# Scan of a gated linear recurrence: products of two heads on halves of the rows, and exponents shared with GpSimd

## The chip, the cores and the metric

One core of one Trainium2 chip. The metric is the device time of one execution in microseconds. The kernel before has a median of 3609.92 us over three runs (3606.88 to 3610.23).

## The reference, cut to what matters

The reference runs two transformer-like stacks after each other on 512 tokens of width 1024, in float32. The change touches only the recurrent mixer of the last two layers. It has six heads of key and value width 64 and runs in both directions of the sequence:

```python
logf, k = log(max(f, tiny)), (1 - lb) * sigmoid(-z)     # f = lb + (1 - lb) * sigmoid(z)
bc = cumsum(logf)                                       # over the tokens
scores[t, s] = sum_k q[t, k] * k[s, k] * exp(bc[t, k] - bc[s, k])    # s <= t
o = scores @ v
```

The backward direction is the same on the flipped sequence, with its own k and logf, and the outputs are added. The recurrence is written in chunks there; the kernel computes the same sum over all 512 tokens as scores times values.

## The kernel before, in words

Two phases of kind "scan", one for each of the last two layers, do this work (`scan(i)` for each engine: PE from L1138, ACT from L1691, DVE from L2428, POOL from L2731). A scan has three blocks of two heads; keys and queries of a block lie on 128 partitions, head 0 on rows 0 to 63 and head 1 on rows 64 to 127. Each block has two units: forward (d = 0) and backward (d = 1), so six units, u = 0 to 5.

The 512 tokens are four tiles of 128. Scores between different tiles ("pairs") are products of queries and keys that are scaled to the tile ends (KF, QF, QX; the own tile's product KS x QR is there too, and is overwritten below where it isn't masked). Inside a tile the exponent of the decay must not be split at a far point, so a tile is halved seven times: at level m (64, 32, 1, 2, 4, 8, 16) queries of one half of each piece of 2m tokens meet keys of the other half, both scaled to the middle. The exponents of both sides for all seven levels of a unit stand in one half of WL, 7 x 512 columns; the halves alternate by unit.

The engines' work in a unit, in their order:
- DVE: `level_exponents(u + 1)`, 14 subtractions of 128x256 (L2447, L2448), two for each level; `weigh_ends(u + 1)` (L2458, L2459); `finish` of the block before (L2495); `merge` of this unit's levels 2 to 6, ten predicated copies out of PSUM into AM (L2489); `weigh_levels(u + 1)`, seven products with the keys (L2470).
- ACT: copies of the pairs out of PSUM (L1742), the scaled early part (L1798), copies of levels 0 and 1 (L1760), `outputs` of the block before in forward units (L1784), one exponential over 128x3584 (L1729), end queries (L1719), end decays (L1704 to L1708), and `squares` in backward units (L1771).
- POOL: `both_keys` in forward units (L2775); `queries(u)` (L2750): for each level four products of 64x128 that write the queries padded with zeros, head 0's in the upper rows and one half of the columns, head 1's in the lower rows and the other half; four memsets at the start of the scan make the zeros (L2793, L2794); then the early part is added to the residual (L2787) and `roots` gives the inverse roots of the outputs' norms (L2554, L2556).
- PE: pairs, first all of head 0 and then all of head 1, each with 64 rows, alternating between PSUM banks 0 and 1 (L1162); ten 512-column products of the output projection's early part (L1209), which belong to other work and fill the time; levels, four 128x128x128 products each, alternating between banks 2 and 3 (L1175); in backward units, once everything is merged, the own products, 32 of 128x128 by 128 columns (L1192), of which each head uses 64 columns; in forward units a transposition of the block before (L1228).

A float32 product of the program stands in the trace as two MATMUL instructions and two LDWEIGHTS. The order of the work is written out by hand in these functions. Engines meet at semaphores: `pair_ready` and `pair_taken`, `level_ready` and `level_taken` for PSUM, `query_ready` and `level_weighed` for operands, `level_diff` and `level_decay` around the exponential, `unit_ready` after the end queries.

## Time and profile before

| | us |
|---|---|
| median of three runs | 3609.92 |
| the profiled execution | 3608.73 |
| its span, first to last instruction | 3606.9 |
| PE busy in the span | 3403.3 |
| POOL busy in the span | 1523.8 |

The profile is of one execution. Engines are PE (TensorE matmul), PEld (its weight loads), DVE (VectorE), ACT (ScalarE), POOL (GpSimd) and SP (SyncE). A line such as L1175 is a line of the kernel before. In a timeline a row merges like instructions that follow each other: its start, its length, the count behind x, and in brackets how long the engine stood idle before it and which instruction released it. The granted clock of PE is given as a share of its full speed.

### The profile page before, as it was taken

The page shows a single profiled execution, that of the slowest core. Times are in us where ns is not written, and L with a number is a line of the kernel's source. Part 1 is how long each engine was busy: PE and PEld are TensorE (multiplying, and loading weights), DVE is VectorE, ACT ScalarE, POOL GpSimd, SP SyncE. Part 2 cuts the span into 40 slices and gives each one's busy share as a digit, 9 for nine tenths or more (in the row PEclk, how much of TensorE's full clock was granted, in tenths as well). Part 3 has the DMA queues.
Part 4 walks back from the last instruction along what each step waited for, and adds up shares of the span by engine and source line. Part 5 has one row for each costly group of instructions (what it writes and reads, how often), then busy time and mean ns, then how long its engine had stood idle before and what let it go on. Part 6 is the DMA issues. An engine that isn't in the chain of part 4 may idle for free. (4 is left out here: it accounts for less than half of the span.)

```text
span 3606.9 us, 44868 instructions
## 1 busy us (share of the span) xinstructions
PE 3403.3 (94%) x16256; PEld 2606.0 (72%) x16256; DVE 2147.2 (60%) x3611; ACT 976.5 (27%) x2253; POOL 1523.8 (42%) x1487
## 2 busy tenths in 40 slices
PE   8989999999999998999999988899999978899998
PEld 5665555555546966888888756588888856668887
DVE  7577646544442176455556688378864687545654
ACT  2166210001120054211122264322202335432211
POOL 1044322222321033544454448456645536645654
PEclk9999999999999999999999989999999998899999
DMA  7300223333321100244432200234442200022222
GB/s 247 128 1 7 94 99 120 114 111 119 115 72 47 48 1 13 100 164 160 161 109 82 68 12 9 67 135 160 159 146 95 89 26 15 10 74 89 86 88 82
DMA packets 91098, 317.69 MB, mean 88 GB/s; under 512 B 10816, under 2 KB 13152, under 8 KB 90880
## 3 DMA queue, kind: packets, MB, share of 16 engines
q1 hardware_dynamic: 64224, 218.34, 18.6%
q10 hardware_dynamic: 24768, 90.19, 6.8%
q0 software_dynamic: 1888, 6.29, 0.6%
q8 instruction: 133, 2.18, 0.2%
q14 instruction: 85, 0.70, 0.1%
HBM read 312.68 MB, written 2.10 MB: 87 GB/s over the span
## 5 line engine op out<-in xcount | busy, mean ns | idle before, releaser
L1242 PE MATMUL ps<-arena 128*128 128x256 f32 (+1 forms) x3744 | 951.6, 408 | 5.3 <-DVE arena L2181 5.2
L1242 PEld LDWEIGHTS ps<-arena 128*128 128x128 f32 x3744 | 710.6, 190 | 210.8 <-issue 7.9
L2604 POOL TENSOR_TENSOR arena<-ring,arena 128x512 f32<-128x512 f32 (+1 forms) x140 | 182.5, 1303 | 842.2 <-PE ps L1242 842.2
L1242 PE MATMUL ps<-arena,ring 128*128 128x256 f32 (+1 forms) x1968 | 506.4, 409 | 3.1 <-ACT arena L1551 3.1
L1242 PEld LDWEIGHTS ps<-arena,ring 128*128 128x128 f32 x1968 | 373.3, 190 | 114.6 <-ACT arena L1551 5.9
L1242 PE MATMUL ps<-hbuf,ring 128*128 128x256 f32 (+1 forms) x1696 | 432.8, 410 | 12.4 <-ACT hbuf L1658 10.9
L1242 PEld LDWEIGHTS ps<-hbuf,ring 128*128 128x128 f32 x1696 | 330.9, 196 | 96.9 <-issue 13.3
L2201 DVE TENSOR_TENSOR arena<-ps,arena 128x256 f32<-128x256 f32 (+1 forms) x180 | 80.1, 445 | 341.8 <-PE ps L1242 236.2
L611 PE MATMUL ps<-hbuf,ring 128*128 128x512 f32 x736 | 268.7, 528 | 4.3 <-ACT hbuf L1658 2.5
L2089 DVE CUSTOM_DVE_ANT_0 aring<-aring,csil,adab 128x1024 f32<-128x1024 f32 x176 | 261.3, 1506 | 1.8
L2206 DVE SCALAR_TENSOR_TENSOR resid<-ps,mod,resid 128x256 f32<-128x256 f32 (+2 forms) x296 | 137.4, 482 | 188.3 <-PE ps L1242 183.7
L2587 POOL TENSOR_TENSOR arena<-ring 128x512 f32<-128x512 f32 (+1 forms) x140 | 179.8, 1284 | 155.8 <-PE ps L1242 147.5
L611 PEld LDWEIGHTS ps<-hbuf,ring 128*128 128x128 f32 x736 | 142.0, 193 | 129.5 <-issue 119.6
L2206 DVE SCALAR_TENSOR_TENSOR resid<-arena,mod,resid 128x256 f32<-128x256 f32 (+1 forms) x168 | 109.7, 672 | 204.2 <-ACT arena L1551 200.9
L2598 POOL TENSOR_TENSOR arena<-ring 128x512 f32<-128x512 f32 (+1 forms) x140 | 220.6, 1575 | 0.0
L2656 POOL TENSOR_SCALAR arena<-arena,small 128x512 f32<-128x512 f32 (+2 forms) x144 | 102.7, 726 | 268.1 <-DVE small L1957 268.1
L1551 ACT ACTIVATE arena<-ps 128x256 f32<-128x256 f32 (+1 forms) x140 | 57.6, 411 | 533.9 <-PE ps L1242 533.9
L2593 POOL TENSOR_TENSOR arena<-arena,ring 128x512 f32<-128x512 f32 (+1 forms) x140 | 190.2, 1359 | 19.5 <-issue 0.9
L1544 ACT ACTIVATE arena<-ps 128x256 f32<-128x256 f32 (+1 forms) x168 | 68.2, 406 | 470.8 <-PE ps L1242 460.6
L1242 PE MATMUL ps<-hbuf,arena 128*128 128x256 f32 (+1 forms) x672 | 175.8, 404 | 0.0
L1242 PEld LDWEIGHTS ps<-hbuf,arena 128*128 128x128 f32 x672 | 127.7, 190 | 34.4
L2268 DVE SCALAR_TENSOR_TENSOR arena<-arena 128x512 f32<-128x512 f32 x88 | 141.7, 1610 | 3.1
(302 smaller groups left out, 5258.2 us busy)
## 6 DMA issues: line engine op xcount, KB each, us to landing
aring<-in_ada ACTq DMA_DIRECT2D x172, 512.0 KB, 4.7
ring<-in_mlp SPq DMA_DIRECT2D x128, 512.0 KB, 3.8
ring<-in_up SPq DMA_DIRECT2D x88, 512.0 KB, 3.3
ring<-in_in SPq DMA_DIRECT2D x56, 512.0 KB, 3.2
ring<-in_down SPq DMA_DIRECT2D x32, 512.0 KB, 3.5
ring<-in_odd_in SPq DMA_DIRECT2D x24, 512.0 KB, 3.2
arena<-in_ada SPq DMA_DIRECT2D x16, 512.0 KB, 13.8
ring<-in_out SPq DMA_DIRECT2D x16, 512.0 KB, 3.2
```

The lines of the kernel that those rows point to most:

```text
L611: mm = nc.tensor.matmul(slot[:, lo:hi], ring[:, c % RING, k, :], src[:, kt, lo:hi], start=kt == k0, stop=kt == k0 + nkt - 1)
L1242: return nc.tensor.matmul(ps[:, bank, 0:p.tw], w, x, start=start, stop=stop, skip_group_check=True)
L1544: nc.scalar.activation(second_sum(i, n)[:, 0:tw], ps[:, XB[n % 2], 0:tw], ACT.Copy).then_inc(quick_act, 1)
L2089: nc.vector.tensor_tensor_reduce(wt, wt, csil[:, 0, :], 1.0, adab[:, layer, nb:nb + 1], ALU.mult, ALU.add, mod[:, layer, nb, 0:1]).then_in ...
L2201: return nc.vector.tensor_tensor(home(p, half, lo, lo + tw), turned_view(p, product), turned_view(p, kept), ALU.add)
L2206: x = nc.vector.scalar_tensor_tensor(out=X[:, blk, a_:b_], in0=src[:, a_ - lo:b_ - lo], scalar=mod[:, layer, p.gate + blk, s_:s_ + 1], in1 ...
L2268: nc.vector.scalar_tensor_tensor(out=v, in0=u[:, 2:S + 2], scalar=CFW[:, blk, 2:3], in1=v, op0=ALU.mult, op1=ALU.add).then_inc(conv_out, 1)
L2587: nc.gpsimd.tensor_tensor(s[0], f1[:, 0:h], f1[:, h:2 * h], ALU.add).then_inc(wsum_ready, 1)
L2593: nc.gpsimd.tensor_tensor(s[1], s[0], f0[:, 0:h], ALU.subtract).then_inc(wsum_ready, 1)
L2598: nc.gpsimd.tensor_tensor(s[2], f0[:, 0:h], f1[:, 0:h], ALU.subtract).then_inc(wsum_ready, 1)
L2604: nc.gpsimd.tensor_tensor(s[3], f0[:, h:2 * h], s[1], ALU.subtract).then_inc(wsum_ready, 1)
L2656: nc.gpsimd.tensor_scalar(v, v, small[:, 12 + i % 4:13 + i % 4], 1.0, ALU.mult, ALU.mult).then_inc(pair_scaled, 1)
```

## The change

The change has four parts.

Queries: one product of 128x256 for each level in place of four of 64x128, without padding; the memsets go, and the buffer has 16 places instead of 8. Exponents: of the two subtractions of a level the second moves from DVE to POOL, which makes those of unit u + 1 ahead of `queries(u)`, after a wait for the levels of unit u - 1; the exponential waits for both. Products: pairs alternate between the two heads' row halves; a level becomes eight products with 64 rows and 64 columns, also alternating; pairs and levels share the banks 0 to 3, two banks (one for each head) for a place, places alternating. Own products: each head multiplies only its own 64 columns of the values. On POOL the third early part is added after the first queries.

```diff
--- before.py
+++ after.py
@@ -407,8 +407,8 @@
 def level_queries(v):
-    k = v % 8
-    return (X, H)[k // 4][:, 2 * (k % 4):2 * (k % 4) + 2, S:T]
+    k = v % 16
+    return (X, H)[k // 8][:, k % 8, S:T]
 def own_values(hx):
@@ -497,6 +497,7 @@
+level_diff_pool = sem("level_diff_pool")
@@ -859,7 +860,18 @@
 def pair_index(blk, d, hx, j):
-    return 14 * blk + 8 * d + (4 - d) * hx + j - d
+    return 14 * blk + 8 * d + 2 * (j - d) + hx
+def pair_place(blk, d, j):
+    return 21 * blk + 11 * d + j - d
+def level_place(v):
+    return 21 * (v // 14) + 11 * (v // 7 % 2) + 4 - v // 7 % 2 + v % 7
+def scan_bank(place, hx):
+    return 2 * (place % 2) + hx
 def s_slot(i):
@@ -1137,6 +1149,16 @@
     def scan(i):
...
+        def place_free(place):
+            blk, k = place // 21, place % 21
+            d, k = k // 11, k % 11
+            if k < 4 - d:
+                pe.wait_ge(pair_taken, pair_index(blk, d, 1, k + d) + 1)
+            else:
+                pe.wait_ge(level_taken, 14 * blk + 7 * d + k - 3 + d)
@@ -1145,22 +1167,23 @@
-                for hx in range(2):
-                    rows = slice(64 * hx, 64 * hx + 64)
-                    for j in range(d, 4):
-                        r = pair_index(blk, d, hx, j)
-                        if r >= 2:
-                            pe.wait_ge(pair_taken, r - 1)
-                        for t in (range(j, 4) if d == 0 else range(j)):
+                for j in range(d, 4):
+                    place = pair_place(blk, d, j)
+                    if place >= 2:
+                        place_free(place - 2)
+                    ts = range(j, 4) if d == 0 else range(j)
+                    for t in ts:
+                        for hx in range(2):
+                            rows = slice(64 * hx, 64 * hx + 64)
...
-                            mm = nc.tensor.matmul(ps[:, r % 2, t * P:(t + 1) * P], lhs, rhs, start=True, stop=True)
-                        mm.then_inc(pair_ready, 1)
+                            mm = nc.tensor.matmul(ps[:, scan_bank(place, hx), t * P:(t + 1) * P], lhs, rhs, start=True, stop=True)
+                            if t == ts[-1]:
+                                mm.then_inc(pair_ready, 1)
@@ -1168,13 +1191,15 @@
-                    if v >= 2:
-                        pe.wait_ge(level_taken, v - 1)
+                    place = level_place(v)
+                    place_free(place - 2)
...
-                        mm = nc.tensor.matmul(ps[:, 2 + v % 2, t * P:(t + 1) * P], WL[:, 7 * (1 - d) + li, t * P:(t + 1) * P],
-                                              level_queries(v)[:, t // 2, t % 2 * P:(t % 2 + 1) * P], start=True, stop=True)
-                    mm.then_inc(level_ready, 1)
+                        for hx in range(2):
+                            rows = slice(64 * hx, 64 * hx + 64)
+                            mm = nc.tensor.matmul(ps[:, scan_bank(place, hx), t * 64:(t + 1) * 64], WL[rows, 7 * (1 - d) + li, t * P:(t + 1) * P],
+                                                  level_queries(v)[rows, t * 64:(t + 1) * 64], start=True, stop=True)
+                            if t == 3:
+                                mm.then_inc(level_ready, 1)
@@ -1189,8 +1214,8 @@
-                            mm = nc.tensor.matmul(ps[:, SO_BANK[hx], t * P:(t + 1) * P], AM[:, hx, j, t * P:(t + 1) * P],
-                                                  VR[:, j, P * b:P * b + P], start=j == 0, stop=j == 3)
+                            mm = nc.tensor.matmul(own_values(hx)[:, t], AM[:, hx, j, t * P:(t + 1) * P],
+                                                  VR[:, j, P * b + 64 * hx:P * b + 64 * hx + 64], start=j == 0, stop=j == 3)
@@ -1726,20 +1751,21 @@
+            act.wait_ge(level_diff_pool, 6 * n + u + 1)
...
         def take_pairs(u):
...
-            for hx in range(2):
-                hh = 2 * blk + hx
-                for j in range(d, 4):
-                    r = pair_index(blk, d, hx, j)
-                    act.wait_ge(pair_ready, r + 1)
+            for j in range(d, 4):
+                for hx in range(2):
+                    hh = 2 * blk + hx
+                    act.wait_ge(pair_ready, pair_index(blk, d, hx, j) + 1)
...
-                    nc.scalar.activation(AM[:, hx, j, lo:hi], ps[:, r % 2, lo:hi], ACT.Copy).then_inc(pair_taken, 1)
+                    from_ = ps[:, scan_bank(pair_place(blk, d, j), hx), lo:hi]
+                    nc.scalar.activation(AM[:, hx, j, lo:hi], from_, ACT.Copy).then_inc(pair_taken, 1)
         def take_levels(u):
@@ -1747,7 +1773,7 @@
-                act.wait_ge(level_ready, v + 1)
+                act.wait_ge(level_ready, 2 * v + 2)
@@ -1756,7 +1782,7 @@
-                        from_ = ps[s0:s0 + m, 2 + v % 2, :].rearrange("p (t h x) -> p h t x", t=4, h=2)[:, hx, :, k * m:(k + 1) * m]
+                        from_ = ps[s0:s0 + m, scan_bank(level_place(v), hx), 0:C].rearrange("p (t x) -> p t x", t=4)[:, :, k * m:(k + 1) * m]
@@ -2445,7 +2471,6 @@
-                nc.vector.tensor_tensor(w[:, :, 1], x[:, :, 1], bd, ALU.subtract)
...
         def weigh_ends(u):
@@ -2477,7 +2502,7 @@
-                dve.wait_ge(level_ready, v + 1)
+                dve.wait_ge(level_ready, 2 * v + 2)
@@ -2485,7 +2510,7 @@
-                    src = ps[:, 2 + v % 2, :].rearrange("p (t h b m) -> p h t b m", t=4, h=2, m=m)[:, hx]
+                    src = ps[:, scan_bank(level_place(v), hx), 0:C].rearrange("p (t b m) -> p t b m", t=4, m=m)
@@ -2731,6 +2756,29 @@
+            def level_exponents(u):
+                if u >= 6:
+                    return
+                b, d = u // 2, u % 2
+                e = E[:, 3 * d + b]
+                src = e[:, :, 1 - d:129 - d]
+                if u == 0:
+                    pool.wait_ge(cumulated, 6 * n + 6)
+                if u >= 2:
+                    pool.wait_ge(level_ready, 2 * (42 * n + 7 * (u - 1)))
+                    pool.wait_ge(query_ready, 42 * n + 7 * (u - 1))
+                for li, m in enumerate(LEVELS):
+                    nb = 64 // m
+                    w = WL[:, 7 * (1 - d) + li, :].rearrange("p (t b x m) -> p t x b m", t=4, x=2, m=m)
+                    x = src.rearrange("p t (b x m) -> p t x b m", x=2, m=m)
+                    bd = (e[:, :, m:129:2 * m] if m < 64 else e[:, :, 64:65])[:, :, 0:nb].unsqueeze(3).broadcast_to([P, 4, nb, m])
+                    y = nc.gpsimd.tensor_tensor(w[:, :, 1], x[:, :, 1], bd, ALU.subtract)
+                y.then_inc(level_diff_pool, 1)
             def queries(u):
@@ -2738,18 +2786,13 @@
-                    if v >= 8:
-                        pool.wait_ge(level_ready, v - 7)
-                    w = WL[:, 7 * (1 - d) + li, :].rearrange("p (t b x m) -> p t x b m", t=4, x=2, m=m)[:, :, 1 - d]
-                    q = QR[:, b, :].rearrange("p (t b x m) -> p t x b m", t=4, x=2, m=m)[:, :, 1 - d]
-                    dst = level_queries(v).rearrange("p a (c h b m) -> p a h c b m", c=2, h=2, m=m)
-                    for hx in range(2):
-                        rows = slice(64 * hx, 64 * hx + 64)
-                        for half in range(2):
-                            x = nc.gpsimd.tensor_tensor(dst[rows, half, hx], w[rows, 2 * half:2 * half + 2],
-                                                        q[rows, 2 * half:2 * half + 2], ALU.mult)
-                    x.then_inc(query_ready, 1)
+                    if v >= 16:
+                        pool.wait_ge(level_ready, 2 * (v - 15))
+                    w = WL[:, 7 * (1 - d) + li, :].rearrange("p (g x m) -> p x g m", x=2, m=m)[:, 1 - d]
+                    q = QR[:, b, :].rearrange("p (g x m) -> p x g m", x=2, m=m)[:, 1 - d]
+                    dst = level_queries(v).rearrange("p (g m) -> p g m", m=m)
+                    nc.gpsimd.tensor_tensor(dst, w, q, ALU.mult).then_inc(query_ready, 1)
             def roots(blk, level):
@@ -2788,17 +2831,15 @@
-            for half in (X, H):
-                spare = half[:, :, S:T].rearrange("p k (c h v) -> p k h c v", c=2, h=2)
-                nc.gpsimd.memset(spare[0:64, :, 1], 0.0)
-                nc.gpsimd.memset(spare[64:P, :, 0], 0.0).then_inc(pool_step, 1)
-                steps[0] += 1
-                pool.wait_ge(pool_step, steps[0])
-            add_early(EARLY_AT[0, "ends"], 42 * n)
+            level_exponents(0)
+            add_early(EARLY_AT[0, "ends"][0:2], 0)
...
                 if u and u % 2 == 0:
                     both_keys(u // 2, 42 * n + 7 * u)
+                level_exponents(u + 1)
                 queries(u)
+                if u == 0:
+                    add_early(EARLY_AT[0, "ends"][2:3], 0)
                 add_early(EARLY_AT.get((u, "levels"), ()), 42 * n + 7 * u + 7)
...
```

## Rows read from the trace of the kernel before

**Rows 1.** Page, part 1: busy us (share) xinstructions of each engine

```profile
PE 3403.3 (94%) x16256; PEld 2606.0 (72%) x16256; DVE 2147.2 (60%) x3611; ACT 976.5 (27%) x2253; POOL 1523.8 (42%) x1487
```

**Rows 2.** Timeline, DVE, both scans: start us, us, engine line op out<-in xcount [idle<-releaser]

```profile
2133.15 0.42 DVE L2447 TENSOR_TENSOR arena<-aring 128x256 f32<-128x256 f32 x1 [0.64 <-ACTq L563]
...
2301.58 0.75 DVE L2495 SCALAR_TENSOR_TENSOR hbuf<-ps,arena 128x512 f32<-128x512 f32 x1 [11.62 <-PE ps L1228]
...
2987.69 0.42 DVE L2447 TENSOR_TENSOR arena<-aring 128x256 f32<-128x256 f32 x1 [0.64 <-ACTq L563]
...
3161.46 0.75 DVE L2495 SCALAR_TENSOR_TENSOR hbuf<-ps,arena 128x512 f32<-128x512 f32 x1 [12.08 <-PE ps L1228]
```

**Rows 3.** Timeline, PE, the second block of the first scan

```profile
2198.34 6.22 PE L1162 MATMUL ps<-arena 64*128 64x128 f32 x40
2204.49 5.79 PE L1209 MATMUL ps<-hbuf,ring 128*128 128x512 f32 x10
2210.12 1.95 PE L1175 MATMUL ps<-hbuf,arena 128*128 128x128 f32 x16
...
2214.79 1.13 PE L1175 MATMUL ps<-resid,arena 128*128 128x128 f32 x8 [0.30 <-DVE arena L2489]
...
2220.30 0.93 PE L1162 MATMUL ps<-arena 64*128 64x128 f32 x6 [1.65 <-ACT arena L1719]
...
2226.26 6.85 PE L1209 MATMUL ps<-hbuf,ring 128*128 128x512 f32 x10
2232.95 3.02 PE L1175 MATMUL ps<-hbuf,arena 128*128 128x128 f32 x24
...
2241.95 7.41 PE L1192 MATMUL ps<-arena 128*128 128x128 f32 x64 [0.86 <-DVE arena L2489]
```

**Rows 4.** Timeline, ACT and DVE in the same block

```profile
2216.17 3.21 ACT L1729 ACTIVATE arena<-arena 128x3584 f32<-128x3584 f32 x1
...
2236.17 3.62 DVE L2489 COPY_PREDICATED arena<-arena,ps 128x256 f32<-128x256 int32 x6 [1.56 <-ACT arena L1760]
```

**Rows 5.** Timeline, PE, levels of the second unit

```profile
2184.77 2.04 PE L1175 MATMUL ps<-resid,arena 128*128 128x128 f32 x8 [4.24 <-DVE arena L2489]
```

**Rows 6.** Windows, line L2750 alone; then groups by form (scan 1; whole span)

```profile
2132.00:2310.00 178.00, 92.29 (x168) 0.89 0.07 25
...
L2448 DVE TENSOR_TENSOR arena<-aring 128x256 f32<-128x256 f32 x42 | 28.0, 667 | 0.0
...
L2643 POOL TENSOR_TENSOR arena<-arena 128x256 f32<-128x256 f32 x24 | 15.9, 676 | 0.0
```

**Rows 7.** Timeline, DVE and POOL, start of the first scan

```profile
2133.49 1.49 DVE L2448 TENSOR_TENSOR arena<-aring 128x256 f32<-128x256 f32 x1
...
2133.20 1.50 POOL L2775 TENSOR_TENSOR arena<-arena 128x512 f32<-128x512 f32 x1 [5.97 <-ACTq L563]
```

**Rows 8.** Timeline, PE, attention and a norm; group of line L1742, scan 1

```profile
186.08 1.36 PE L944 MATMUL ps<-arena 64*128 64x256 f32 x12 [1.17 <-ACT arena L1421]
...
2326.76 1.93 PE L1098 MATMUL ps<-ones,arena 128*128 128x1 f32 x16
...
L1742 ACT ACTIVATE arena<-ps 128x384 f32<-128x384 f32 (+3 forms) x42 | 16.8, 414 | 15.6 <-PE ps L1162 15.0
```

**Rows 9.** Windows: us, busy (x) by engine, PEclk (granted clock), DMA; then timeline, PE, start

```profile
2200.20:2203.60 3.40, 3.25 (x23) 2.82 (x24) 3.32 (x7) 2.08 (x5) 2.57 (x5) 1.00 0.00 0
2203.60:2207.00 3.40, 3.40 (x8) 1.84 (x8) 1.29 (x2) 0.78 (x3) 0.00 (x0) 0.50 0.00 0
2213.80:2217.20 3.40, 2.83 (x24) 2.50 (x23) 2.91 (x6) 2.76 (x9) 1.36 (x3) 1.00 0.01 2
2326.50:2329.80 3.30, 2.67 (x24) 2.50 (x23) 0.18 (x1) 1.75 (x3) 2.09 (x2) 1.00 0.34 138
2329.90:2336.70 6.80, 5.12 (x13) 4.09 (x13) 6.52 (x11) 5.60 (x9) 0.00 (x0) 0.50 0.00 0
...
13.89 18.05 PE L1073 MATMUL ps<-ones,hbuf 128*128 128x1 f32 x84 [13.89 <-ACT hbuf L1828]
```

## The prediction

> **What bounds the kernel now.** I read the page first: PE is busy 94% of the span, POOL 42% [rows 1]. That says nothing about one stage, so I went to the timeline of the two scans, the only stages that the diff touches. They run from the DVE's first level exponents to its last output: 2133.2 to 2302.3 and 2987.7 to 3162.2 us, 169.2 and 174.5 us, 343.7 in all [rows 2]. The rest of the span stays.
>
> Inside a scan I followed PE through one block, that is two units, forward and backward [rows 3]. Own products of the block before take 7.4 us; then pairs 6.2, the early part of the output projection 5.8, levels and the wait behind them 10.2; the backward unit has pairs 6.0, early 6.7, levels 9.0. One block is 51 us and nearly all of it is a serial chain on PE and its evictions. Two things in it aren't PE work: pairs advance as ACT copies them out, and the 10.2 us run over ACT (outputs, the 3.2 us exponential, then the end queries, for which PE waits 1.65 us) [rows 3, 4]. The levels come every 1.43 us (1.13 of PE and 0.30 of waiting for the DVE merge [rows 3]). In steady blocks POOL and DVE run just ahead: the DVE sat idle for 1.56 us before it began the merge of the backward unit at 2236.2 [rows 4].
>
> Only the first block is bound elsewhere: in its second unit the DVE works through exponents and ends before it can merge, and PE waits 4.24 us for it [rows 5].
>
> **The change, part by part.**
>
> (a) *Queries, 28 to 7 instructions a unit.* Now 168 of them take 92 us of a scan, 0.55 us each, 15.4 us a unit [rows 6]. A POOL operation of 128x256 takes 0.676 us [rows 6], so seven take 4.7 us. The four memsets at each start go too.
>
> (b) *Half the exponents to POOL.* The DVE sheds 42 operations of 0.667 us a scan [rows 6]; POOL gains 42 of 0.676 us. They disturb each other: a DVE operation issued beside a 128x512 one on POOL lasted 1.49 us, as long as that one (1.50) [rows 7]; the one ahead of it, with POOL idle, took 0.42 [rows 2]. I take the two as taking turns, 0.9 us for each pair of operations: 0.676 of POOL and half of the DVE's 0.42. From below a pair costs 0.68 (full overlap), from above 0.676+0.667 = 1.34; the shape of rows 7 is nearest to turns. So the DVE's exponents take 7 x 0.9 = 6.3 us instead of 14 x 0.667 = 9.3, or 3.0 us less, and POOL's load a unit is 14 x 0.9 = 12.6 us against 15.4. In steady blocks both are hidden behind PE. They count in the first block alone. At the very start POOL's exponents replace memsets beside which the DVE ran free, so the DVE's 7 operations take the 6 us that 14 did: no gain. In the second unit I credit the 3.0 us plus a small lead from earlier queries: **-3.5 us a scan**, bounds 0 and -9 (PE's queries came up to 4 us late there).
> New wait: POOL's exponents of the next unit stand ahead of the queries of this one, and themselves wait for the levels before. 7 x 0.9 = 6.3 us plus one query of 0.9; PE needs the first query after pairs and early products, at least 2 + 4.5 us later. A tie in backward units, so at most some 0.7 us; I take 0.
>
> (c) *Pairs of both heads side by side.* Alternating row halves overlap: in the attention, 12 matmuls of this kind, eight of 256 columns and four of 128, took 1.36 us [rows 8]; at the 0.116 us that 128 columns take in the own products (7.41/64, [rows 3]) their 20 times 128 columns would take 2.3 one after another. So 40 instructions need 20 slots of 0.11 us, and ACT's copies set the pace: 16.8 us a scan, 2.8 a unit [rows 8], about 3.5 forward with its 8 and 2.3 backward with its 6 shorter ones. Forward 6.2 becomes about 4 us; backward 6.0 becomes 3.4, as ACT is at its end decays first. With the clock at its low level it is 5.0 and 4.0.
>
> (d) *Levels on halves of the rows.* Before, 8 slots of 128 columns; now 16 instructions in 8 slots of 64. But the weights are still 128 columns, and a product cannot follow faster than its weights: 16 matmuls of one column took 1.93 us, 0.112 each behind the first [rows 8], the very pace of the 128-column own products. So a level still needs 0.9 us: no gain.
>
> (e) *Own products of 64 columns.* By the same rows 64 x 0.112 = 7.2 us against 7.4: no gain at a full clock.
>
> (f) *What (d) and (e) do to the clock.* This is where I put the result. The granted clock fell from 2.4 to 1.2 GHz behind the pairs, in which PE counted as 3.25 of 3.4 us busy, but with half of its rows; it held behind full-height levels that came every 1.4 us [rows 9]. It fell as well behind the single-column products of the norm, though weight loads were back to back there (PEld 2.50 of 3.3 us) [rows 9]. And 84 single-column products without a gap took 18.05 us, 0.215 each, so they stayed at the low pace from the first to the last [rows 9], twice the 0.112. Weight loads neither hold nor lift the clock; what streams through the rows does. The new levels stream half the columns through the same slots, with half the rows each: the same work in the array as half a level before, much like the pairs that lost the clock. So I expect it to fall in the second half of a level phase. The own products come next. Behind a weight load at the low pace 64 columns leave the array empty for most of each slot, nearer to the single-column stretch that never rose than to dense products, so I expect the clock not to come back in them: 64 x 0.213 + 0.35 = 14.0 us instead of 7.4, **+6.6 us a block, 3 blocks, 2 scans: +39.6 us**. It recovers only in the early products, which are dense.
> Levels: the last one or two at 8 x 0.213 = 1.7 us of PE in place of 0.9: +1.0 us in a backward unit; in a forward one ACT's chain of 10.2 us hides it. Early products: forward now starts low, +1.0 (as in the backward one now, 6.7 against 5.8); backward unchanged.
> The Trainium skill ("TensorE: Matmul & The Clock Gate", Part 1: The HAM clock gate) calls the throttled state the default, which activity releases; if it meant any PE instruction, the weight loads of (d) and (e) would keep the clock and the sum would be the one of the first rival; rows 9 speak against that reading.
>
> **The sum.** A steady block: pairs -1.2 (6.2 to 5.0) and -2.0 (6.0 to 4.0), early +1.0, levels +1.0: -1.2 us; four such blocks -4.8. First blocks: -3.5 from (b), pairs -1.5, early and levels at a low clock +3: -2.0 each, -4.0. Own products +39.6. Together +30.8: 3608.7 (the profiled execution; span 3606.9 and 1.8 around it) + 30.8 = 3639.5; the median of three runs is 3609.9, 1.2 above, so I say **3640 us**. Its own range: all level phases from their first third at the low pace and queries a little late, +55 (3665); two of six own products caught at full clock, +17 (3627).
>
> **The rivals.**
> *1. The clock holds.* For it: through the levels of [rows 9] PE had gaps too and held; the first three levels of a phase come back to back, and if the dense early products carry over, the own products start at the full pace. Against it: the pairs. Price: own 0, early and levels 0, pairs -2.2 and -2.6 in four blocks (-19), first blocks -3.5 each with little of the pairs on the path (-7): about -26, 3584 us. This is the case on the other side. It decides at one place: the clock at the start of the own products. With the rest of this case as it is, 26/6.6, or four of six low, bring it back to even; with the low clock's price on pairs, early products and levels (17 us over all six) it is about three. A quarter.
> *2. POOL takes the bound.* Strided or broadcast operands make a POOL operation 1.3 us rather than 0.9: 14 x 1.3 = 18.2 us a unit, queries late by some 3 us in each backward unit, 18 us over six. With a holding clock 3602, with a falling one near 3655. One in ten.
> *3. Row halves do not load weights side by side in this order* (eviction banks or the count of instructions, 32 a level, in the way). A level takes 16 x 0.112 = 1.8 us and the merges wait: 0.4 to 0.7 us for each of 84 levels, +35 to +59 on rival 1: about 3630. Rows 8 speak against it. One in twenty.
>
> **The numbers.** Forecast 0.61, rival 1 0.24, rival 2 0.10, rival 3 0.05. Measurement tells no change from one of 0.2%, 7 us. Faster by more: rival 1 and a part of 2, 0.27. Same: mixtures of 1 and the forecast (about three own products low) and of 2, 0.08. Slower: 0.65. Cases of both signs hold most of the chance, so the range reaches from rival 1 to the forecast's upper end: 3582 to 3664; the forecast's own is 3627 to 3665.
>
> **What would show each step.** Right: own products at about 14 us a block, with a granted clock of 0.5 in their stretch; the last levels of a phase 1.8 us apart; 16 instructions of a level within 1.1 us at full clock; POOL operations of 0.7 to 0.95 us; forward pairs within 4 to 5 us. Wrong: own products at 7.4 us under a clock of 1.0 (rival 1; then expect 3584); PE waiting for POOL ahead of levels (rival 2); a level of 1.8 us under a full clock (rival 3).

## The result, and the profile after

The changed kernel takes 3632.14 us (median of four runs, 3630.5 to 3632.71) against 3610.07 us before (four runs too): a ratio of 1.0062, 95% interval 1.0049 to 1.0074, slower by 22 us. The profiled execution took 3632.71 us with a span of 3630.9, and the mean granted clock of its core fell from 0.969 to 0.953. From the DVE's first exponents to its last output both scans now take 185.1 us, where they took 169.2 and 174.5 [rows 2]: +26.5 us in the two. From the span that takes back 2.5 us ahead of the first scan (it began at 2130.68 instead of 2133.15), in code that the change doesn't touch. In the twelve profiled executions of this document the first scan begins anywhere from 2129.96 to 2134.57, so these 2.5 us are spread and no effect.

The timeline of PE for the second block of the first scan, which answers to [rows 3]:

```profile
2188.36 13.92 PE L1217 MATMUL ps<-arena 128*128 128x64 f32 x64 [0.87 <-DVE arena L2514]
2202.20 5.07 PE L1184 MATMUL ps<-arena 64*128 64x128 f32 x40
2207.20 4.56 PE L1234 MATMUL ps<-hbuf,ring 128*128 128x512 f32 x10
2211.69 2.00 PE L1199 MATMUL ps<-hbuf,arena 64*128 64x64 f32 x32
...
2217.84 3.68 PE L1199 MATMUL ps<-resid,arena 64*128 64x64 f32 x32 [0.21 <-DVE arena L2514]
...
2222.49 3.21 PE L1184 MATMUL ps<-arena 64*128 64x128 f32 x24
2225.63 5.51 PE L1234 MATMUL ps<-hbuf,ring 128*128 128x512 f32 x10
...
2234.40 1.11 PE L1199 MATMUL ps<-hbuf,arena 64*128 64x64 f32 x16 [0.24 <-ACT arena L1786]
2238.93 5.38 PE L1199 MATMUL ps<-hbuf,arena 64*128 64x64 f32 x48 [3.43 <-DVE arena L2514]
```

The 64 own products (L1217) take 13.92 us instead of 7.41, with no gap between them, and so do all six such stretches (13.91 to 13.92). Pairs (L1184) are shorter, 5.1 and 3.2 us for 6.2 and 6.0. The early products (L1234) are shorter too. The levels (L1199) begin at the pace of before, 1.1 us each, and end at half of it, two in 3.68 us. In the backward unit there is a wait of 3.43 us for the merge that was not there.

Windows over the same block (start and end, length, busy time of PE, its weight loads, DVE, ACT and POOL, then the granted clock, the share of DMA and GB/s):

```profile
2188.40:2202.20 13.80, 13.80 (x64) 13.68 (x64) 12.38 (x16) 0.93 (x8) 10.80 (x13) 0.50 0.00 1
2202.20:2204.70 2.50, 2.50 (x23) 2.50 (x24) 0.00 (x0) 1.31 (x9) 0.00 (x0) 0.50 0.00 0
2207.30:2211.70 4.40, 4.40 (x12) 1.73 (x12) 0.00 (x0) 0.45 (x3) 0.00 (x0) 1.00 0.00 0
2211.70:2217.80 6.10, 5.36 (x81) 4.88 (x80) 2.60 (x5) 4.28 (x16) 3.83 (x5) 0.96 0.13 36
2217.80:2222.30 4.50, 4.46 (x36) 4.23 (x36) 2.27 (x7) 4.50 (x6) 0.64 (x2) 0.50 0.00 0
```

The clock stands at 1.2 GHz (0.50) through the whole 13.8 us of own products, in which PE and its weight loads have hardly a gap. It is granted in full for the early products and most of the levels, and falls to 0.50 in the last two levels, although PE is busy for 4.46 of 4.50 us there. In the backward unit it is at 1.00 again for the first four levels, and at 0.50 for the three behind the wait of 3.43 us (2238.9 to 2244.3), which lead into the next own products.

The late merge in the backward unit, DVE's timeline and then POOL's:

```profile
2222.24 5.03 DVE L2495 TENSOR_TENSOR arena<-arena 128x256 f32<-128x256 f32 x7
2227.19 6.38 DVE L2473 TENSOR_TENSOR arena<-aring 128x256 f32<-128x256 f32 x7
2234.04 1.20 DVE L2483 TENSOR_TENSOR arena<-arena 128x512 f32<-128x512 f32 x1 [0.47 <-issue]
2235.17 1.75 DVE L2484 TENSOR_TENSOR arena<-arena 128x512 f32<-128x512 f32 x1
...
2237.50 2.68 DVE L2514 COPY_PREDICATED arena<-arena,ps 128x256 f32<-128x256 int32 x4
```

```profile
2221.66 5.33 POOL L2779 TENSOR_TENSOR arena<-aring 128x256 f32<-128x256 f32 x7 [4.85 <-issue]
2226.95 2.75 POOL L2795 TENSOR_TENSOR resid<-arena 128x256 f32<-128x256 f32 x3
```

Before, the merge of this unit began at 2236.17 after 1.56 us of idling [rows 4]; now the DVE comes to it without a pause. Its seven weights stand beside POOL's seven exponents, its own seven exponents beside POOL's queries, and they follow each other every 0.7 to 0.9 us. Even so, its way from the first weight to the merge is no longer than before (15.3 us, 2222.24 to 2237.50; before it was 15.2, 2219.42 to 2234.61). What moved is PE: it has run out of free banks 13.3 us after the first weight, at 2235.51, where before that was 17.9 us (2237.31), since pairs and early products between take less. Grouped over the first scan, DVE (the line of exponents) and POOL (exponents, queries):

```profile
L2473 DVE TENSOR_TENSOR arena<-aring 128x256 f32<-128x256 f32 x42 | 37.5, 960 | 0.6 <-ACTq L564 0.6
...
L2779 POOL TENSOR_TENSOR arena<-aring 128x256 f32<-128x256 f32 x42 | 31.6, 784 | 29.4 <-issue 20.4 <-PE ps L1199 8.9
L2795 POOL TENSOR_TENSOR resid<-arena 128x256 f32<-128x256 f32 x24 | 21.7, 931 | 4.2 <-issue 4.2
```

The last numbers are the busy time of the group and the mean length of one instruction in ns. An exponent on DVE took 0.667 us before [rows 6] and 0.960 now.

### The profile page after: what moved, and what is told of

It is laid out like the page before. It is cut to its first block and busy times, and to the rows that moved or that the text cites. A ratio compares the mean times of both kernels' runs of the same rounds, so it can differ in the third digit from the quotient of the medians.

```text
span 3630.9 us, 45969 instructions
## 1 busy us (share of the span) xinstructions
PE 3423.5 (94%) x16928; PEld 2640.2 (73%) x16928; DVE 2140.3 (59%) x3527; ACT 971.4 (27%) x2253; POOL 1471.3 (41%) x1311
## 6 DMA issues: line engine op xcount, KB each, us to landing
arena<-in_ada SPq DMA_DIRECT2D x16, 512.0 KB, 13.8
```

## The experiments

All times are compared with the kernel before, run on the same chip. "Scans" is the sum of both scans from the DVE's first exponents to its last output in the profiled execution; the three stretches are those of the first scan: from its start to the first own products, from there to the second, and to the third. They are read from one execution of each kernel, and the two scans of one execution, the same work twice, differ by up to 5.3 us (before: 169.2 and 174.5), so differences of a few us in this column are no more than hints.

| kernel | ratio to before, 95% | median us | scans us | stretches us |
|---|---|---|---|---|
| before | 1 | 3610.07 | 343.7 | 57.9, 50.9, 48.1 |
| the changed kernel | 1.0062 (1.0049 to 1.0074) | 3632.14 | 370.2 | 57.7, 56.8, 51.4 |
| own products wide | 0.9988 (0.9979 to 0.9997) | 3601.64 | 335.2 | 57.4, 47.8, 46.4 |
| before, own products narrow | 1.0079 (1.0066 to 1.0092) | 3637.14 | 369.4 | 59.6, 51.8, 58.2 |
| levels streamed twice | 0.9959 (0.9947 to 0.9972) | 3594.27 | 326.5 | 57.4, 47.3, 46.6 |
| exponents on DVE | 1.0041 (1.0029 to 1.0054) | 3623.65 | 359.1 | 53.7, 55.5, 52.5 |
| all three | 0.9886 (0.9873 to 0.9900) | 3571.34 | 306.1 | 51.8, 46.6, 40.9 |
| both wide, exponents shared | 0.9904 (0.9891 to 0.9918) | 3576.86 | 316.0 | 57.4, 47.4, 40.9 |
| before, pairs side by side | 0.9930 (0.9917 to 0.9944) | 3583.78 | 317.6 | 59.6, 45.4, 41.1 |
| all three, 28 query instructions | 0.9884 (0.9867 to 0.9900) | 3567.58 | 300.1 | 54.2, 42.4, 40.9 |
| all three, exponents ahead | 0.9886 (0.9871 to 0.9901) | 3567.94 | 302.6 | 50.8, 47.4, 40.9 |
| the last two together | 0.9862 (0.9845 to 0.9878) | 3558.68 | 292.8 | 49.2, 45.3, 40.9 |

### The clock: three kernels

**Own products wide.** The changed kernel with 128 columns in the own products.

```diff
-mm = nc.tensor.matmul(own_values(hx)[:, t], AM[:, hx, j, t * P:(t + 1) * P],
-                      VR[:, j, P * b + 64 * hx:P * b + 64 * hx + 64], start=j == 0, stop=j == 3)
+mm = nc.tensor.matmul(ps[:, SO_BANK[hx], t * P:(t + 1) * P], AM[:, hx, j, t * P:(t + 1) * P],
+                      VR[:, j, P * b:P * b + P], start=j == 0, stop=j == 3)
```

> The changed kernel with the own products alone back at 128 columns (both heads' values, the other head's half unread). Clock theory (halved products let the clock fall to 1.2 GHz ahead of the own products, and products of 64 columns cannot lift it): the 64 products start at the low clock and the clock comes back within them, so each of the six stretches takes 9 to 11 us instead of 13.9, some -24 us in all: about 3608 us. Rival, that the stretch is slow for another reason (columns of one head read at a stride, weights at a slower pace): it stays at 13.9 or goes to 7.4 at once with an unchanged clock ahead of it. Rival, that the lost time lies in VectorE's lateness and not here: 3628 to 3634.

Its timeline of PE in the second block, and windows over the two parts of that row:

```profile
2189.74 9.85 PE L1217 MATMUL ps<-arena 128*128 128x128 f32 x64 [0.86 <-DVE arena L2514]
```

```profile
2189.80:2194.80 5.00, 5.00 (x23) 5.00 (x24) 5.00 (x8) 0.00 (x0) 5.00 (x7) 0.50 0.01 3
2194.80:2199.50 4.70, 4.70 (x43) 4.60 (x41) 4.70 (x6) 0.93 (x8) 4.70 (x6) 0.99 0.00 0
```

The same 64 products stream twice the columns and take 9.85 us instead of 13.92: 23 products in the first 5 us at the low clock, 43 in the next 4.7 at the full one. Over six stretches it is 57.6 us against 83.5. The ratio went from 1.0062 to 0.9988, 27 us, where 24 were expected; 35 us of scans, of which the own products are 26, and more lies in the pairs behind them, which start at the full clock (3.6 us forward, for 5.07). That the columns as such were slow is out: more of them ran faster.

**Before, own products narrow.** The same edit backwards, on the kernel before.

> The kernel before with the own products alone narrowed to 64 columns. The clock is full when they start there. Clock theory as I hold it (the level products let it fall, the narrow own products only fail to lift it): 64 products still in 7.2 to 7.4 us at the full clock, 3606 to 3611 us, no difference. Rival, that the narrow own products lose the clock by themselves within their 7 us: a part of each stretch at the low clock, 9 to 14 us each, 3620 to 3649 us.

I expected no difference, and it is 29 us slower. PE's timeline and windows, from the second stretch of own products of the first scan on:

```profile
2243.19 11.63 PE L1192 MATMUL ps<-arena 128*128 128x64 f32 x64 [0.86 <-DVE arena L2489]
2254.74 9.41 PE L1162 MATMUL ps<-arena 64*128 64x128 f32 x40
2264.08 7.29 PE L1209 MATMUL ps<-hbuf,ring 128*128 128x512 f32 x10
```

```profile
2243.30:2245.90 2.60, 2.60 (x24) 2.60 (x24) 2.60 (x5) 0.04 (x1) 2.43 (x5) 0.97 0.00 0
2246.20:2254.80 8.60, 8.60 (x42) 8.48 (x41) 8.60 (x15) 0.93 (x8) 8.12 (x15) 0.50 0.00 0
```

The stretch starts at the full clock, 24 products in 2.6 us, and loses it, without any gap between the products; the rest runs at the low clock, and so do the 40 pair products behind (9.41 us for 6.22) and a part of the early products (7.29 for 5.79). Three of the six stretches went so (11.6 to 11.8 us), three stayed at 7.4. Own products cost 12.9 us more over both scans, and what follows them another 13: products of 64 columns lose the clock on their own, and the price lies half behind them.

**Levels streamed twice.** The changed kernel; each level product reads its 64 query columns twice, and the copies leave the second 64 result columns unread.

```diff
-mm = nc.tensor.matmul(ps[:, scan_bank(place, hx), t * 64:(t + 1) * 64], WL[rows, 7 * (1 - d) + li, t * P:(t + 1) * P],
-                      level_queries(v)[rows, t * 64:(t + 1) * 64], start=True, stop=True)
+twice = level_queries(v)[rows, t * 64:(t + 1) * 64].unsqueeze(1).broadcast_to([64, 2, 64])
+mm = nc.tensor.matmul(ps[:, scan_bank(place, hx), t * P:(t + 1) * P], WL[rows, 7 * (1 - d) + li, t * P:(t + 1) * P],
+                      twice, start=True, stop=True)
```

> The changed kernel with the level products alone streaming every query column twice (128 columns a product instead of 64, the copy unread; rows, weights and count of products as they are). Clock theory: the clock is full through the backward levels, the own products start at it and take 7.4 us or little more each instead of 13.9, and waits at the low clock in the levels shorten by some 0.5 to 1 us a unit: about -40 us, 3590 us (3586 to 3600). If products on half the rows count for half whatever their columns, or if narrow own products lose the clock on their own: own 10 to 14 us each, 3610 to 3632. If the number of streamed columns set the pace of the levels, they would be longer, up to 0.4 us a level, 84 levels, +34.

```profile
2210.79 1.16 PE L1200 MATMUL ps<-resid,arena 64*128 64x128 f32 x16 [0.27 <-DVE arena L2515]
2212.19 2.06 PE L1200 MATMUL ps<-resid,arena 64*128 64x128 f32 x32 [0.24 <-DVE arena L2515]
...
2231.72 5.38 PE L1200 MATMUL ps<-hbuf,arena 64*128 64x128 f32 x48 [3.46 <-DVE arena L2515]
2237.98 11.86 PE L1218 MATMUL ps<-arena 128*128 128x64 f32 x64 [0.88 <-DVE arena L2515]
```

PE's timeline of the second block: a level of 16 instructions takes 1.16 us with 128 columns and 1.11 with 64, so the columns are nearly free, and the last two levels of the forward unit take 2.06 us in place of 3.68. The ratio went from 1.0062 to 0.9959, 37 us off for doubled work, with 40 expected. Four of the six own stretches take 7.4 us with their 64 columns; two take 11.4 and 11.9. The one shown started at the full clock and lost it. Windows over its levels and over its two parts:

```profile
2231.70:2237.00 5.30, 5.28 (x48) 5.22 (x48) 2.80 (x6) 1.83 (x7) 0.00 (x0) 0.51 0.00 0
2238.00:2240.40 2.40, 2.40 (x21) 2.40 (x22) 2.40 (x4) 0.00 (x0) 2.40 (x4) 0.97 0.03 7
2240.60:2249.80 9.20, 9.20 (x46) 9.08 (x45) 9.08 (x11) 0.93 (x8) 8.24 (x10) 0.50 0.00 0
```

The three levels behind the wait of 3.46 us ran at the low clock in spite of their 128 columns; it came back just ahead of the own products, which then lost it.

### The exponents on GpSimd, and the kernels that put the edits together

**Exponents on DVE.** The changed kernel, all 14 subtractions of a unit on the DVE.

```diff
 nc.vector.tensor_tensor(w[:, :, 0], bd, x[:, :, 0], ALU.subtract)
+nc.vector.tensor_tensor(w[:, :, 1], x[:, :, 1], bd, ALU.subtract)
...
-level_exponents(0)
 add_early(EARLY_AT[0, "ends"][0:2], 0)
...
-level_exponents(u + 1)
 queries(u)
```

ACT's wait for POOL's half goes with them.

> The changed kernel with all level exponents on VectorE again (14 instructions a unit, none on GpSimd). VectorE is late in the backward unit of the middle block (PE waits 3.4 us for the merge) and in the first block. Theory A, that GpSimd's exponents bring this lateness, since each VectorE instruction beside one of them lasts longer and the order of units is shifted: the 3.4 us wait goes twice, and the first blocks lose 1 to 3 us: 3622 to 3630. Theory B, that VectorE is late because pairs and levels of PE now end sooner, and GpSimd's share is still a net help (VectorE 81.5 us of work a scan instead of 89.5): the waits for the merge grow by 1 to 3 us a unit, 3634 to 3645. The own products stay at 13.9 us under both.

The time is the one of theory A, and its mechanism holds for the length of the instructions. The DVE's groups over the first scan, then its timeline in the backward unit of the middle block:

```profile
L2473 DVE TENSOR_TENSOR arena<-aring 128x256 f32<-128x256 f32 x42 | 19.6, 466 | 0.0
L2472 DVE TENSOR_TENSOR arena<-aring 128x256 f32<-128x256 f32 x42 | 18.0, 428 | 0.6 <-ACTq L564 0.6
```

```profile
2225.18 0.41 DVE L2472 TENSOR_TENSOR arena<-aring 128x256 f32<-128x256 f32 x1
2225.51 0.41 DVE L2473 TENSOR_TENSOR arena<-aring 128x256 f32<-128x256 f32 x1
```

84 exponents keep the DVE busy for 31.3 us (19.6 and 18.0 by line, but instructions of the two lines overlap); in the changed kernel half as many took 37.5. They follow each other every 0.335 us where POOL is idle (14 of them in 4.8 us), and seven take 6.38 us beside POOL. So the exponents that POOL took over were worth less than nothing to the DVE. The scans are 11.1 us shorter, 7.6 by the ratios, and 8.0 of the 11.1 lie in the first stretches of the two scans, where the DVE is the bound (57.7 to 53.7 and 53.8 us).

The wait of 3.4 us, though, did not go twice, as theory A had it. In the first scan it is still 2.01 us; in the second it is gone (0.46), but there PE's early products took 6.2 us, for 5.7, and PE came later. Theory B's mechanism, that PE now comes sooner, is in the wait too, and what the sharing adds to it differs from scan to scan.

**All three edits**, and **the two wide ones with the exponents left shared**:

> The changed kernel with three edits at once: level products stream each query column twice (128 columns, the copy unread), own products at 128 columns (half unread), all level exponents on VectorE. Clock theory with the exponents as a cost of their own: own 7.4 us in all six stretches (two of six took 11.4 to 11.9 with the levels alone doubled), -8.7 to the 3594 of that kernel, and the -8.5 that the exponents gave at the low clock on top: 3577 (3573 to 3583). Rival, that the exponents on VectorE only helped because the levels ran at the low clock: 3586 or above. A version that beats both kernels if it holds.

> As the one before, but with half the exponents on GpSimd as in the changed kernel. Clock theory: own 7.4 us in all six stretches, 3586 (3582 to 3590). If products of 64 columns had cost nothing once the levels are doubled (their 11.4 and 11.9 us from a wait of VectorE's merge ahead of them): those two stay long, 3590 to 3595. Its distance to the kernel with exponents on VectorE is their price at the full clock: 8 us by the theory that an instruction of one engine lengthens the other's, 0 or negative by the rival that half the work on GpSimd relieves VectorE.

PE's timeline, second block, of the one with shared exponents:

```profile
2187.39 7.41 PE L1218 MATMUL ps<-arena 128*128 128x128 f32 x64 [0.88 <-DVE arena L2515]
...
2215.98 4.56 PE L1235 MATMUL ps<-hbuf,ring 128*128 128x512 f32 x10
```

The same place as in the kernel with the levels alone doubled, the levels of PE and a window over the own products behind them:

```profile
2228.49 5.38 PE L1200 MATMUL ps<-hbuf,arena 64*128 64x128 f32 x48 [3.47 <-DVE arena L2515]
2234.80:2242.00 7.20, 7.20 (x64) 7.17 (x64) 7.20 (x10) 0.93 (x8) 7.20 (x10) 1.00 0.01 2
```

The wait and the levels behind it are those of that kernel to 0.01 us, and own products of 128 columns keep the clock (7.41 us) where those of 64 lost it (11.86). All six own stretches take 7.41 us in both. With the exponents shared it is 3577 us, 57 less than the changed kernel by the ratios (1.0062 and 0.9904), and the two differ only in how many columns PE streams for no use and in the places where the copies find the results. That is below the 3586 expected: the scans are 10.5 us shorter than with the levels alone doubled, where 8.7 were expected, but the ratios are 20 us apart. The two profiled executions are 16.9 us apart, and of the 6.4 outside the scans 3.4 lie ahead of the first one, within the spread named above, and 2.6 behind the second, where the next 48 products took 23.9 us with the levels alone doubled and 22.6 with both wide. In the scans alone the two doublings give 54 us (370.2 to 316.0). The exponents on the DVE give 9.9 us of scan more (316.0 to 306.1), 6.5 by the ratios: their price is there at the full clock too, and 9.6 of the 9.9 lie in the first stretches. The kernel with all three edits is at 3571 us, below the 3573 to 3583 expected. In its middle blocks PE still waits for the merge, 1.90 us in the first scan and in the second as long as with the exponents shared:

```profile
3064.56 5.50 PE L1200 MATMUL ps<-resid,arena 64*128 64x128 f32 x48 [3.40 <-DVE arena L2515]
```

**Before, pairs side by side.** The kernel before with the pair products in the new order and the shared banks, nothing else; levels padded on whole rows, four query instructions, exponents on the DVE.

```diff
-for hx in range(2):
-    for j in range(d, 4):
-        r = pair_index(blk, d, hx, j)
+for j in range(d, 4):
+    place = pair_place(blk, d, j)
...
-        mm = nc.tensor.matmul(ps[:, r % 2, t * P:(t + 1) * P], lhs, rhs, start=True, stop=True)
+            for hx in range(2):
+                mm = nc.tensor.matmul(ps[:, scan_bank(place, hx), t * P:(t + 1) * P], lhs, rhs, start=True, stop=True)
```

> The kernel before with the pair products alone changed: two heads in turn on halves of the rows, in the shared banks; levels padded on whole rows, four query instructions a level, exponents on VectorE, own products at 128 columns, all as before. By my steps: forward pairs 6.2 to 4 us, backward 6.0 to 3.4, of which most is eaten by VectorE and GpSimd behind: -8.8 in all, 3600. If the 28 query instructions of GpSimd bound the kernel of before wholly: 3608, no gain. If the pairs lay bare: -2.4 a unit, up to -25, 3583.

```profile
2197.58 1.83 PE L1184 MATMUL ps<-arena 64*128 64x128 f32 x28
2199.91 1.26 PE L1184 MATMUL ps<-arena 64*128 64x128 f32 x12 [0.50 <-ACT arena L1764]
2201.10 4.56 PE L1231 MATMUL ps<-hbuf,ring 128*128 128x512 f32 x10
```

The gain lies bare: 25 us by the ratio. PE's timeline shows two sources. Forward pairs take 3.6 us instead of 6.2, and the early products behind them 4.56 instead of 5.8, since the clock no longer falls after the forward pairs as it did in [rows 9]. Over both scans the pairs take 31 us less and the early products 13, and 16 are given back in the levels, which now reach their operands early and wait. The 3600 I expected forgot the second source and hid too much of the first; that the time fits the 3583 for pairs lying bare is in part luck, as that figure had no early products in it.

**28 query instructions**, four for each level with 64 columns each, in the kernel with all three edits:

```diff
-nc.gpsimd.tensor_tensor(dst, w, q, ALU.mult).then_inc(query_ready, 1)
+for part in range(4):
+    g = slice(part * (64 // m), (part + 1) * (64 // m))
+    x = nc.gpsimd.tensor_tensor(dst[:, g], w[:, g], q[:, g], ALU.mult)
+x.then_inc(query_ready, 1)
```

> The kernel with doubled level products, own products at 128 columns and all exponents on VectorE (3571 us), with the query of a level made by four instructions of 64 columns again instead of one of 256 (28 a unit; the padding stays away). By my step on the queries: GpSimd's work a unit goes from 5.7 us to some 16 us (0.56 us an instruction in the kernel before), longer than the 8.3 us in which PE does the levels at the full clock, so every unit is bound by it: +5 to +8 us a unit in four units a scan, and VectorE's weights beside them stay longer: 3610 to 3630. Rival, that VectorE's exponents and merges bound the scan and GpSimd had slack: below +5, 3571 to 3576. If instructions of a quarter of the columns last 0.25 us instead of 0.56, it is 7 us a unit: 3575 to 3585.

The first expectation fell; the rival with slack on GpSimd came nearest. The ratio is the same, 0.9884 against 0.9886 with intervals of 5 to 6 us either way, and the scans are 6.0 us shorter, for a reason that none of my theories had. The first stretch is 2.4 us longer and the second 4.2 shorter. DVE's timeline in the second block, first with one instruction, then with four:

```profile
2210.29 5.87 DVE L2496 TENSOR_TENSOR arena<-arena 128x256 f32<-128x256 f32 x7
...
2225.45 2.70 DVE L2515 COPY_PREDICATED arena<-arena,ps 128x256 f32<-128x256 int32 x4
```

```profile
2213.70 1.46 DVE L2496 TENSOR_TENSOR arena<-arena 128x256 f32<-128x256 f32 x3
2215.08 0.54 DVE L2473 TENSOR_TENSOR arena<-aring 128x256 f32<-128x256 f32 x1
...
2223.96 3.60 DVE L2515 COPY_PREDICATED arena<-arena,ps 128x256 f32<-128x256 int32 x6
```

Beside GpSimd's instructions of 256 columns seven weights take 5.87 us, 0.84 each; beside those of 64 columns three take 1.46, 0.49 each (all seven 3.18), and an exponent lasts 0.54. GpSimd is busy longer (two rows of its queries in this unit, 5.68 and 7.25 us, against 2.76 and 3.63) and holds the DVE less, so the DVE is at the merge 12.0 us after its first weight instead of 15.2. The merge starts 36.6 us after the block's own products instead of 39.7, and PE's wait for it shrinks from 1.90 to 0.37 us.

It goes the other way too. In the first stretch the merge ends earlier, so that the weights behind it meet GpSimd's queries, and one of them stands still. DVE, then POOL, read from 2166.3 us on:

```profile
2166.23 3.98 DVE L2496 TENSOR_TENSOR arena<-arena 128x256 f32<-128x256 f32 x1
```

```profile
2166.10 3.73 POOL L2798 TENSOR_TENSOR hbuf<-arena 128x64 f32<-128x64 f32 x13
```

GpSimd's instructions follow each other here every 0.28 us, against 0.47 in the middle block, and the one DVE instruction lasts as long as thirteen of them. All seven weights take 6.11 us, for 2.43 in the kernel with wide queries, where GpSimd had just finished. That is 1.1 us of the 2.4; the rest is in the levels, which stand still for 4.80 us (1.34 with wide queries) and then run at a low clock (0.59). Why the DVE gets its turns in one place and stands still in the other is open.

**Exponents ahead.** The DVE makes the second unit's exponents before the first weights:

```diff
 level_exponents(0)
 weigh_ends(0)
+level_exponents(1)
 weigh_levels(0)
 for u in range(6):
-    level_exponents(u + 1)
+    if u:
+        level_exponents(u + 1)
```

> The same kernel (3571 us), with VectorE's exponents of the second unit moved ahead of the weights of the first, into the 7.3 us in which VectorE waits for ScalarE's exponential. In the first block PE's levels wait for merges that queue behind these exponents (14 instructions, 7 us beside GpSimd): merges start some 6 us earlier, the levels of the first unit take 9 to 10 us instead of 14.5 and stay at the full clock: -4 to -6 us a scan, 3560 (3558 to 3565). Rival, that the ScalarE order or GpSimd's early additions hold the first block anyway: 3568 to 3572.

The levels of the first unit went from 14.5 to 10.4 us as expected, but those of the second from 9.4 to 12.4, as the DVE was late for them instead, and the second stretch grew from 46.6 to 47.4. The scans are 3.5 us shorter, and the ratio doesn't show it: 3568 us, where 3558 to 3565 were expected.

**The last two together:**

> The last two edits together on the 3571 us kernel (exponents of the second unit ahead of the first weights; queries in four instructions of 64 columns). Each shortened another stretch: the first shortened the way from the scan's start to the first own product (61.4 to 60.4 us), the second the middle block (46.6 to 42.4 us) by letting VectorE's weights run faster between GpSimd's shorter instructions. If these are separate causes: 1 + 4 us a scan, less the 2.4 us that the short instructions add to the first block: 3563 (3559 to 3567). If both only move the same wait for VectorE's merge: 3567 to 3571.

3558.68 us, just below the 3559 to 3567 expected, a ratio of 0.9862: 50 us below the kernel before and, by the ratios, 72 below the changed one. The scans are 13.3 us shorter than with the three edits alone, where the two parts by themselves gave 6.0 and 3.5, so they help each other, by this one execution of each. The DVE's weights in the first unit:

```profile
2144.61 3.18 DVE L2496 TENSOR_TENSOR arena<-arena 128x256 f32<-128x256 f32 x7 [2.55 <-ACT arena L1755]
```

They took 5.84 us with the exponents ahead and wide query instructions, and 3.19 with narrow queries alone. Each edit alone leaves one wait. Counted from the start of the scan, the DVE begins the first merge at 28.0 us with the three edits alone. With narrow queries it is 25.8, as the exponents of the second unit (6.8 us) still stand ahead of it. With the exponents ahead it is 25.9, as PE's levels wait for the slow weights. With both it is 22.5.

## Why the prediction was right, and where it was not

The forecast was 3640 us and slower; it is 3632. By the terms of its sum, over both scans:

| term | predicted | measured |
|---|---|---|
| own products | +39.6 | +39.0 |
| four steady blocks without them | -4.8 | -12.9 |
| first blocks | -4.0 | 0 |
| behind the last own products | none | +0.5 |
| sum | +30.8 | +26.5 |

The total owes something to luck: the steady blocks came out 8.1 us better than forecast and the first blocks 4.0 worse, which cancel in part.

**The clock, step (f), was right in its main term and is shown.** 13.92 us a stretch where 14.0 were forecast, six of six, at a granted clock of 0.5 from the first product to the last; the early products at the full clock again; and, in forward units and in the last block, the fall in the second half of the levels. In the backward units of the first two blocks it was another way: the clock was low behind waits of 3.4 to 4.1 us, and it is so with doubled levels too. What the narrow levels did there was not to bring it back: with doubled levels and waits of 3.47 us and more the own products began at the full clock. The two kernels that put columns back, each at one place, took 27 and 37 us away. The step rested on [rows 9]: a clock that single-column products with dense weight loads had lost or never gained. In the changed kernel PE was busy for 13.80 of 13.80 us and its weight loads for 13.68, at a granted clock of 0.50. The Trainium skill ("TensorE: Matmul & The Clock Gate", Part 1: The HAM clock gate) says that the gate sets the clock by how busy the PE has been of late; by these rows neither the profile's busy time of PE nor that of the loads can be read as that.

**In (f) one thing was missed:** I had narrow own products fail to lift the clock, not lose it. Narrowed in the kernel before, with a full clock ahead, they lost it in three of six stretches. So rival 1, which I let turn on the clock at the start of the own products, needed more than that. Its size was fair: the kernel whose clock holds with all else as changed takes 3577 us, for 3584.

**Pairs, step (c), right in size where the clock was low** (5.07 for 5.0) **and its gain too small in the backward unit** (3.2 for 4.0). What I missed is the clock behind them: it was full again when the forward early products began, so these take 4.56 us where I forecast 6.8, and the backward ones 5.5 where I forecast 6.7. That is 3.4 us a block; the late merge took 4.1 of it back in the middle block of each scan, and left the last one 3.2 and 6.1 us better than before where I had said 1.2.

**The exponents, step (b), had the wrong sign.** I took 14 x 0.667 = 9.3 us for the DVE's exponents and 6.3 for half of them beside POOL. The turns of 0.9 us were right: seven took 6.38. But 0.667 is the length of one, and they overlap: in the first scan before, all 84 kept the DVE busy for 49.2 us, 8.2 a unit. And it was itself a contended duration, stretched by the 28 query instructions that step (a) takes away; alone the 14 need 4.8 us. The two steps were costed one by one from rows in which each other's work was still there. So the gain of 3.5 us a scan was nil, and against the exponents left on the DVE it is a loss of 5.5 us a scan at the low clock and 5 at the full one.

**The other half of step (b), that in steady blocks DVE and POOL stay hidden behind PE, failed too.** The new wait of 3.43 us in the backward unit of the middle block shows it: the levels took 14.1 us there, for 10.0 forecast. It comes in the first place from PE's side. PE wanted the merge 4.6 us sooner after the DVE's first weight than before, mostly by the gain of step (c), and the DVE's 15.2 us up to the merge had only 1.56 us of slack [rows 4]. Sharing the exponents did not shorten that way, and keeping them on the DVE takes the wait away only in part: 2.01 us and none in the two scans at the low clock, 1.90 and 3.40 at the full one. Queries in four narrow instructions shortened the way to 12.0 us, and the wait to 0.37.

Such a DVE instruction lasts 0.41 us alone, 0.83 to 1.07 beside GpSimd's instructions of 256 columns and 0.54 to 0.57 beside most of its 64. The Trainium skill ("GPSIMD Engine Reference", Key points) states that GpSimd shares its SBUF interfaces with VectorE and contends with DVE instructions that have two inputs from SBUF. The trace agrees.

**The queries, step (a):** the instructions have the length forecast (0.93 us for 0.9), and their number is not what matters: four narrow ones for each level do as well as one wide one, as the wide ones hold the DVE's weights longer. What the old form with its padding and half rows cost against the new one wasn't tried by itself. The kernel with pairs side by side and the one with all three edits differ by it, by the order of POOL's first additions and by the levels on half rows: 11.5 us of scans, of which 7.8 lie in the first stretch of the first scan.

**Levels and own products, steps (d) and (e), right:** no gain at the full clock (7.36 us for 7.41, and 1.11 to 1.16 for a level of 1.13). Rivals 2 and 3 are out: PE waited for the DVE and not for POOL ahead of levels, and a level of 16 instructions took 1.11 us at the full clock.

Open is why the clock survived some narrow stretches and not others, what the half rows of the levels alone do to it, as only their columns were varied, and how much of the gain of the pairs comes from the halves in turn and how much from the shared banks.

## What to carry to other kernels

Work that PE doesn't have to do isn't free to remove: a product whose weight load sets its pace streams 64 or 128 columns in the same time, and the 128 keep the clock, here for 54 us of scans. Look at what the array streams ahead of each dense stretch, and fill it, with two row halves side by side or even with columns that nobody reads. Look also at what a faster stage will wait for next: the DVE had 1.56 us of slack here, and PE came 4.6 us sooner. And before moving work from VectorE to GpSimd, take its duration from a place where GpSimd is idle: a duration measured beside GpSimd counts a cost that goes away with GpSimd's own work, and comes back with the work that is moved there.

## What the runs showed of the hardware that was not expected

- Own products of 64 columns, back to back from a full clock, lost it within their stretch (24 in 2.6 us, then 42 in 8.6) in three of six stretches, and kept it in the other three. At 128 columns they regained it from the low level within theirs (23 in 5.0 us, then 43 in 4.7).
- 16 fp32 instructions on halves of the rows stream 64 columns each in 1.11 us and 128 columns each in 1.16, at the full clock.
- A DVE instruction with two inputs of 128x256 lasts 0.41 us (0.335 from start to start) with GpSimd idle, 0.54 to 0.57 beside most GpSimd instructions of 128x64, 0.67 to 0.73 beside those of 64x128 in the kernel before, and 0.83 to 1.07 beside those of 128x256 (0.7 to 1.0 from start to start).
- But one that met a row of GpSimd's 128x64 instructions lasted 3.98 us, over thirteen of them. The reverse is there too: with the exponents ahead, a GpSimd addition of 128x512 beside them lasted 4.10 us, where it took 1.27 with the DVE idle.
